# Expert weights in a ring of ten 2 MB units, read in 16 KB runs, with the gate-up product looping over its rows outside

**Profile.** One profiled execution on the slowest core, in us unless ns is written; L12 is line 12 of the kernel. 1 busy time (PEld: TensorE's weight loads), 2 busy tenths in 40 slices (PEclk: granted clock), 3 DMA queues, 4 the chain that ended last, 5 costly groups with the idle time before them and its releaser, 6 DMA issues.

```text
span 1353.0 us, 13178 instructions
## 1 busy us (share of the span) xinstructions
PE 1184.9 (88%) x5281; PEld 542.8 (40%) x5281; DVE 268.5 (20%) x712; ACT 123.1 (9%) x246; POOL 5.0 (0%) x10
## 2 busy tenths in 40 slices
PE   6999999898979797888888797979797979797987
PEld 6768885533323232323232333333333333333333
DVE  2124312314111111111111111212020202120123
ACT  1014400100101010000000000000000000000012
POOL 1000000000000000000000000000000000000000
PEclk9999999798989898989899989999898989898989
DMA  9633367499999999999999999999999999999930
GB/s 345 258 125 125 125 257 260 156 351 367 387 354 387 377 387 384 387 369 387 378 387 381 387 368 387 378 387 363 387 378 372 387 363 387 361 387 360 388 131 31
DMA packets 217318, 444.21 MB, mean 328 GB/s; under 512 B 6432, under 2 KB 8752, under 8 KB 217168
## 3 DMA queue, kind: packets, MB, share of 16 engines
q1 hardware_dynamic: 217120, 443.36, 89.4%
q10 hardware_dynamic: 144, 0.52, 0.1%
q0 software_dynamic: 32, 0.01, 0.0%
HBM read 442.83 MB, written 1.05 MB: 328 GB/s over the span
## 4 chain that ended last, share of the span: by engine, by line
PE 81%; DMA 16%; ACT 1%; issue 1%; DVE 1%; SPq 1%; DVEq 0%
PE bank L1315 33%; PE bank L1324 19%; DMA down_slot<-in_w_down 15%; PE bank L1143 10%; PE bank L1317 4%; PE bank L1342 2%; PE bank L1151 2%; PE bank L1488 2%; PE bank L1260 2%; PE bank L1336 1%; ACT gates L577 1%; PE bank L1465 1%; PE bank L1132 1%; SPq L470 1%; DMA h<-in_x 0%
## 5 line engine op out<-in xcount | busy, mean ns | idle before, releaser
L1315 PE MATMUL bank<-slot,gates 128*64 128x512 f32 x2048 | 451.0, 593 | 0.1
L1324 PE MATMUL bank<-down_slot,gates 128*64 128x512 f32 x992 | 255.3, 674 | 129.4 <-DMA down_slot<-in_w_down 117.4
L1315 PEld LDWEIGHTS bank<-slot,gates 128*64 128x64 f32 x2048 | 143.2, 137 | 288.0 <-issue 287.7
L1324 PEld LDWEIGHTS bank<-down_slot,gates 128*64 128x64 f32 x992 | 77.4, 155 | 296.3 <-issue 164.6
L1143 PE MATMUL bank<-xnT,slot 128*128 128x256 f32 x512 | 111.4, 379 | 1.3 <-DVE xnT L776 1.3
L999 DVE COPY branches<-bank 128x512 f32<-128x512 f32 x32 | 22.1, 692 | 424.0 <-PE bank L1324 410.4
L954 DVE TENSOR_SCALAR xnT<-bank 128x256 f32<-128x256 f32 x64 | 27.2, 424 | 385.7 <-PE bank L1317 385.7
L1143 PEld LDWEIGHTS bank<-xnT,slot 128*128 128x128 f32 x512 | 97.0, 190 | 15.4 <-issue 2.5
L678 ACT ACTIVATE xnT<-xnT 128x256 f32<-128x256 f32 x64 | 26.6, 416 | 774.4 <-DVE xnT L954 774.4
L1342 PE MATMUL bank<-branches,small 128*128 128x512 f32 x128 | 63.4, 618 | 9.0 <-DVE small L992 8.1
L1307 PEld LDWEIGHTS bank<-xnT,gates 128*128 128x128 f32 x512 | 60.9, 198 | 13.6 <-issue 13.6
(11 more groups left out here) (197 smaller groups left out, 476.6 us busy)
## 6 DMA issues: line engine op xcount, KB each, us to landing
slot<-in_w_gate_up SPq DMA_DIRECT2D x96, 2048.0 KB, 17.3
down_slot<-in_w_down SPq DMA_DIRECT2D x62, 2048.0 KB, 12.7
slot<-in_w_gate_up SPq DMA_DIRECT2D x64, 1024.0 KB, 14.5
slot<-in_w_merge_gate SPq DMA_DIRECT2D x2, 4096.0 KB, 13.8
slot<-in_w_in SPq DMA_DIRECT2D x3, 2048.0 KB, 15.4
slot<-in_w_in SPq DMA_DIRECT2D x1, 4096.0 KB, 24.0
slot<-in_w_branch SPq DMA_DIRECT2D x1, 4096.0 KB, 12.7
slot<-in_w_out SPq DMA_DIRECT2D x1, 4096.0 KB, 22.1
```

Of the source, the lines that this page charges most:

```text
L1315: mm(b[c, :], stationary[:, k, c], w[half][:, k], start=(k == 0), stop=False, skip_group_check=True)
L1324: last = mm(b[c, :], actT[:, k, c], w[half][:, k], start=(k == 0), stop=(k == FT - 1), skip_group_check=True)
```

**Timings so far.**

| what | before |
|---|---|
| median of three runs | 1352.47 us |
| span of the profiled execution | 1353.0 us |
| PE busy | 1184.9 us (88%) |
| DVE busy, ACT busy | 268.5 us, 123.1 us |
| DMA over the span | 444.21 MB, mean 328 GB/s |
| DMA packets | 217318, of which 217168 under 8 KB |
| gate-up product, L1315 | 451.0 us busy |
| down product, L1324 | 255.3 us busy |
| PE waiting at L1324 for the down weights | 117.4 us in 15 waits |
| gather, L1307 (matrix products) | 63.7 us busy |

**Computes.**

```python
def moe_block(hn, w_router, b_router, w_gate_up, b_gate_up, w_down, b_down):
    ...
    logits = (xf @ w_router + b_router).astype(jnp.float32)
    top_val, top_idx = lax.top_k(logits, TOP_K)          # 4 of 32
    top_w = jax.nn.softmax(top_val, axis=-1)
    ...
    def expert_block(args):
        xb, e = args
        gu = xb @ w_gate_up[e] + b_gate_up[e]            # (.., 1024) @ (1024, 2048)
        glu = jnp.minimum(gu[:, ::2], SWIGLU_LIMIT)
        lin = jnp.clip(gu[:, 1::2], -SWIGLU_LIMIT, SWIGLU_LIMIT)
        act = glu * jax.nn.sigmoid(SWIGLU_ALPHA * glu) * (lin + 1.0)
        return act @ w_down[e] + b_down[e]               # (.., 1024) @ (1024, 1024)
```

**Change tried.** The five 4 MB weight tiles become a ring of ten units of 2 MB. A pair has 12 units: four steps of gate-up with one unit for each expert, then two steps of down. A gate-up unit holds 256 rows of the weights in full width, two neighbouring rows on a partition, so that each partition reads one run of 16 KB; a down unit holds 512 rows, four neighbouring rows on a partition, 16 KB too. Because partition p now holds rows 2p and 2p+1 (or 4p to 4p+3), the gather takes its columns with a stride of two and the activations are transposed with a stride of four. Gate-up accumulates into four banks at once, with the loop over inputs outside and that over output chunks inside; its bias products come first. A unit is loaded again as soon as the step that read it is done. The scatter of a pair comes whole, behind the next pair's gate-up. The loops over pairs are unrolled, and the transposes of p stand behind the loop.

```diff
-        gu_slot = [halves(s) for s in slot]
-        dn_slot = halves(down_slot)
+        ring = [t[:, 4096 * n:4096 * (n + 1)] for t in slot + [down_slot] for n in range(2)]
...
+        dn_runs = a["w_down"][0].rearrange("e (q p j) n -> e p q (j n)", p=P, j=2 * ROWS)
+        gu_runs = a["w_gate_up"][0].rearrange("e (m p j) n -> e p m (j n)", p=P, j=ROWS)
...
+            def load_unit(u):
+
+                p, step, half = u // UNITS_PER_PAIR, u % UNITS_PER_PAIR // 2, u % 2
+                e = 2 * p + half
+                rows_of = gu_runs[e][:, step] if step < GU_STEPS else dn_runs[e][:, step - GU_STEPS]
+                sp.dma_start(ring[u % RING], rows_of).then_inc(ld_unit[u % RING], 16)
...
+            for u in range(RING, N_UNITS):
+                ring_used(sp, u - RING)
+                load_unit(u)
...
+            def by_rows(k):
+                return slice(ROWS * P * (k // ROWS) + k % ROWS, ROWS * P * (k // ROWS + 1), ROWS)
+
+            def bias(b, n, cols):
+
+                c32 = slice(E * n, E * (n + 1))
+                for c in cols:
+                    mm(b[c, :], ind[c32, c], bgu[c32, :], start=True, stop=False, skip_group_check=True)
...
+            def gate_up_pair(p):
...
+                def piece(n, m, j):
+                    for half, c in enumerate(AB):
+                        w = ring[(u0 + 2 * m + half) % RING]
+                        last = mm(bank[4 + n][c, :], xg[:, ROWS * m + j, c], w[:, 2 * FF * j + CHUNK * n:2 * FF * j + CHUNK * (n + 1)],
+                                  start=False, stop=(m == GU_STEPS - 1 and j == ROWS - 1), skip_group_check=True)
+                    return last
+
+                pe.wait_ge(ind_made, p + 1)
+                if p:
+                    pe.wait_ge(y_saved, DN * p)
                 pe.wait_ge(xg_saved, 2 * p + 2)
...
+                for half, c in enumerate(AB):
+                    for n in range(GU):
+                        bias(bank[4 + n], n, [c])
+                for m in range(GU_STEPS):
+                    for half in range(2):
+                        ring_landed(pe, u0 + 2 * m + half)
+                    if m < GU_STEPS - 1:
+                        for j in range(ROWS):
+                            for n in range(GU):
+                                last = piece(n, m, j)
+                        last.then_inc(unit_used, 1)
+                for n in range(GU):
+                    for j in range(ROWS):
+                        last = piece(n, GU_STEPS - 1, j)
+                    last.then_inc(gu_done, 1)
+
+            def act_transposes(p, n):
+
+                pe.wait_ge(act_made, GU * p + 2 * (n + 1))
+                for j in range(4):
+                    last = nc.tensor.transpose(bank[4 + n][:, j * P:(j + 1) * P], act[:, 512 * n + j:512 * (n + 1):4], ident)
+                last.then_inc(at_done, 1)
...
+            for p in range(PAIRS):
+                gate_up_pair(p)
+                if p:
+                    scatter_pair(p - 1)
+                else:
+                    begin_output()
+                act_transposes(p, 0)
+                act_transposes(p, 1)
+                down_pair(p)
+                if p + 1 < PAIRS:
+                    pe.wait_ge(hot_made, p + 2)
+                    pe.wait_ge(ct_saved, p + 1)
+                    gather(gather_done, (4, 5), by_rows)
+            scatter_pair(PAIRS - 1).then_inc(job_pe, 1)
```

More of the change, by code:

```diff
@@ L48 @@
 DN = D // CHUNK
-SPLIT = 2
-STEPS = 4
+ROWS = 2
+UNITS_PER_PAIR = 12
+RING = 10
+GU_STEPS = 4
+DN_STEPS = 2
 SLOTS = 64
 PAIRS = E // 2
+N_UNITS = PAIRS * UNITS_PER_PAIR
 ROUNDS = 2
@@ L221, in halves @@
             return [s[:, 4096 * n:4096 * (n + 1)].rearrange("p (k n) -> p k n", k=KT) for n in range(2)]
-        gu_slot = [halves(s) for s in slot]
-        dn_slot = halves(down_slot)
+        job_gu = halves(slot[0]) + halves(slot[3])
+        job_dn = halves(down_slot)
+        ring = [t[:, 4096 * n:4096 * (n + 1)] for t in slot + [down_slot] for n in range(2)]
         h = h_t[:, :].rearrange("p (t n) -> p t n", t=TT)
@@ L317, in build @@
         combT = small[:, 0:T]
-        gl = mo(512)
-        ex = mo(256)
+        gl = mo(1024)
+        glu = [gl[:, 512 * b:512 * b + 256] for b in range(2)]
+        ex = [gl[:, 512 * b + 256:512 * b + 512] for b in range(2)]
         posm = mo(2 * E).rearrange("p (t e) -> p t e", t=TT)
@@ L372, in build @@
         jobs_made = sem("jobs_made")
[L373 to L377, removed]
+        ld_unit = [sem(f"unit_loaded{n}") for n in range(RING)]
+        unit_used = sem("unit_used")
         gu_done = sem("gate_up_done")
@@ L410, in build, with ring_landed, ring_used @@
         tok = lambda t: slice(t * P, (t + 1) * P)
+        def ring_landed(eng, u):
+            eng.wait_ge(ld_unit[u % RING], 16 * (u // RING + 1))
+        def ring_used(eng, u):
+            p, step = u // UNITS_PER_PAIR, u % UNITS_PER_PAIR // 2
+            early = GU_STEPS + DN_STEPS - 2
+            if step < GU_STEPS - 1:
+                eng.wait_ge(unit_used, early * p + step + 1)
+            elif step == GU_STEPS - 1:
+                eng.wait_ge(gu_done, GU * (p + 1))
+            elif step < GU_STEPS + DN_STEPS - 1:
+                eng.wait_ge(unit_used, early * p + step)
+            else:
+                eng.wait_ge(dn_done, DN * (p + 1))
         def unit_ready(eng, name):
@@ L450, in _ @@
             sp.dma_start(W[2], w_br).then_inc(ld["branch"], 16)
[L452 to L470, removed]
+            def load_unit(u):
[3 more added lines that the diff above has]
+                sp.dma_start(ring[u % RING], rows_of).then_inc(ld_unit[u % RING], 16)
             unit_ready(sp, "ga3")
-            load_gate_up(0, 0)
+            for u in range(0, 2):
+                load_unit(u)
             unit_ready(sp, "gb3")
-            load_gate_up(1, 0)
+            for u in range(2, 4):
+                load_unit(u)
             unit_ready(sp, "fo1")
@@ L478, in _ @@
             sp.dma_start(W[3], rows(a["w_out"][0])).then_inc(ld["out"], 16)
-            load_down(0, 0)
+            for u in range(8, 10):
+                load_unit(u)
             unit_ready(sp, "pr7")
             sp.dma_start(gain_ffn, a["ffn_norm"].to_broadcast([P, D])).then_inc(ld["gain_ffn"], 16)
-            load_gate_up(2, 0)
+            for u in range(4, 6):
+                load_unit(u)
             sp.wait_ge(s_zero, 5)
@@ L485, in _ @@
             unit_ready(sp, "out3")
[L486 to L508, removed]
@@ L511, in _ @@
[L511 to L524, removed]
@@ L526, in _ @@
-            sp.wait_ge(gu_done, GU * last + 2)
+            for u in range(6, 8):
+                load_unit(u)
+            for u in range(RING, N_UNITS):
+                ring_used(sp, u - RING)
+                load_unit(u)
+            ring_used(sp, N_UNITS - RING + 1)
             sp.dma_start(prow, a["p"][0, 0].rearrange("(t p) n -> p t n", p=P)).then_inc(ld_tail["p"], 16)
+            sp.dma_start(wpp, a["w_ple_proj"][0].rearrange("(k p) n -> p k n", p=P)).then_inc(ld_tail["ple_proj"], 16)
@@ L528, in _ @@
             sp.dma_start(gain_ple, a["ple_norm"].to_broadcast([P, D])).then_inc(ld_tail["gain_ple"], 16)
-            sp.dma_start(wpp, a["w_ple_proj"][0].rearrange("(k p) n -> p k n", p=P)).then_inc(ld_tail["ple_proj"], 16)
-            sp.wait_ge(gu_done, GU * last + 3)
-            load_down(1, E - 2, gu_slot[2], ld_last_dn)
+            ring_used(sp, N_UNITS - RING + 3)
             for n in range(2):
                 c = slice(512 * n, 512 * (n + 1))
-                sp.dma_start(W[0][:, :, c], rows(a["w_ple_gate"][0])[:, :, c]).then_inc(ld_tail[f"ple_gate{n}"], 16)
+                sp.dma_start(W[2][:, :, c], rows(a["w_ple_gate"][0])[:, :, c]).then_inc(ld_tail[f"ple_gate{n}"], 16)
@@ L669, in save_gathered @@
             def save_gathered(p):
-                for n, b in enumerate((7, 4)):
+                for n in range(2):
                     actE.wait_ge(gather_done, 2 * p + (n + 1))
[L673 to L690, removed]
-                    save_gathered(p + 1)
-                else:
-                    actE.wait_ge(p_transposed, 1)
-                    copy(pT, bank[4][:, :].rearrange("p (k n) -> p k n", k=2)).then_inc(pT_saved, 1)
@@ L696, in _, with sigmoid @@
[L696 to L700, removed]
+                    copy(xg[:, 4 * n:4 * n + 4], bank[4 + n][:, :].rearrange("p (k s) -> p k s", k=4)).then_inc(xg_saved, 1)
+            def sigmoid(p, n):
+                actE.wait_ge(clipped, GU * p + (n + 1))
+                if GU * p + n >= 2:
+                    actE.wait_ge(act_made, GU * p + n - 1)
+                nc.scalar.activation(ex[n % 2], glu[n % 2], ACT.Sigmoid, scale=ALPHA).then_inc(sig_done, 1)
@@ new lines, in save_activations @@
+            def save_activations(p, n):
+                actE.wait_ge(at_done, 2 * p + (n + 1))
+                copy(actT[:, 4 * n:4 * n + 4], bank[4 + n][:, :].rearrange("p (k s) -> p k s", k=4)).then_inc(at_saved, 1)
```

(153 more changed lines are left out.)

81 lines of the change are left out of this document (16 added, 65 removed).

**Effect.** New time over old: 0.9066, so faster.

The kernel after took 1227.16 us (median of four runs, 1226.07 to 1227.58), against 1353.62 us for the kernel before on the same chip: a ratio of 0.9066, 95% interval 0.9047 to 0.9085.

The account below looks back on a forecast made before the run. Transfers and TensorE, nearly level, were taken to bound the expert loop together at 61.5 us a pair. 1352 us less 58 for 15 pairs, plus 2 at the end, gave 1296, rounded to 1295 us; range 1266 to 1326.

Parts of the forecast that it names:

- The transfers are saturated, and a longer run carries more: Expert loop: DMA full at 387 GB/s, share 1.05; runs of 16 KB instead of 2 KB should raise the rate.
- 25.2 MB at 403 GB/s need 62.4 us, at an estimated 410 to 415 some 61 us: Transfer time of one pair's weights in the expert loop with longer runs, against 65.0 us at 387 GB/s.
- TensorE needs 59 to 63 us: TensorE's time per pair after the change, with exposed copy and joints, strided gather and reordered bias; just below or level with transfers.
- the exposed joints: Per pair on TensorE: copy of gathered tokens, some 1.5 us, plus SwiGLU and transposes at the joint to down, 2 us.
- the 56 us that the sum began with: TensorE's pair without the down-weight wait and slow second product: about 65.4 - 7.8 - 2 us.
- 61.5 us a pair: Expected length of a pair in the expert loop, set by transfers and TensorE together, against 65.4 us before.
- 15 pairs save: Gain over the expert loop: 15 pairs at 3.9 us each, 58 us.
- The end keeps its length, with 2 us more: Behind the expert loop: length unchanged, except 2 us more for the transposes of p.
- It ends slower if joints, bias and strides add 12 us: Failure case: 12 us or more on TensorE's 56 and a lower clock give 68 us a pair, near 1385 us; chance 0.05.

**Why the prediction was wrong.**

The forecast was 1295 us, 1266 to 1326; measured were 1227 us. The direction was right, and so was the idea that longer runs carry more and that the wait for the late down weights goes; the forecast gain, 57 us, was less than half of the measured 126. Two steps failed: the transfer time of a pair was put at 61 us and was 58.8, and the gain was counted from steady pairs alone.

**The main cause.** The kernel is 126 us faster because its weights now come at 428 GB/s in place of 380, and that takes two things together: packets of 16 KB, and an order of loads that keeps the queue full. The kernel before had two limits nearly level. One is the transfers: with the new ring and order kept, but packets of 2 KB, the weights go at 387 GB/s, 65.0 us a pair, and the kernel takes 1322 us. The other is the single slot for the down weights: with the old order kept, but weights moved in 16 KB, a pair takes 64.8 us, TensorE waits 6.4 us of them for down weights asked for late, the queue runs dry while TensorE is at a down product (290 and 316 GB/s in windows there, 393 over 400 us), and the kernel takes 1328 us. With both limits lifted a pair takes 58.8 us and the kernel 1227. Against 1354 us that is 32 us for the ring alone, 26 us for the long runs alone, and 127 us for both: some 68 us belong to neither. In the ring the packet size alone is worth 95 us (1322 to 1227), and it is the transfer rate that gives them: 387 against 428 GB/s, over the 382 MB that follow the ten units filled ahead, is 986 against 892 us.

**"The transfers are saturated, and a longer run carries more": right.** The kernel before moved 387 GB/s in full windows, and in the ring 2 KB packets moved 387 GB/s over 400 us, whether they lay side by side in HBM and apart in SBUF (1322 us) or the other way round (1319 us).

**"25.2 MB at 403 GB/s need 62.4 us, at an estimated 410 to 415 some 61 us": mis-sized.** It was 428 GB/s and 58.8 us. The 403 GB/s came from a window in which 4 KB rows and 2 KB runs were in flight together, by all signs a mean of two rates; with the 2 KB part gone the same window shows 424. The rates fit a fixed cost for each packet. An engine at 387/16 GB/s takes 84.7 ns for 2 KB, one at 428/16 takes 612 ns for 16 KB; the line through both has 9.3 ns a packet and 27.2 GB/s without it, or 435 GB/s in all. For 8 and 4 KB it gives 422 and 410, and the ring with its rows in order, which reads runs of 8 and 4 KB, showed 421 to 424 and 408 to 409, and took 1248.6 us where the line gave 1248. The 435 GB/s of the line stand in the Trainium skill too, "DMA: Bandwidth & Descriptors", section "Where 436 GB/s comes from", which puts the ceiling of the 16 ports at 435.2 GB/s; 428 GB/s in this trace lies just under it. Single windows of 10 us went to 439, but the 30 us around them had 425, so they say nothing against it. The line is a fit; what in a packet costs the 9.3 ns no run shows.

**"TensorE needs 59 to 63 us": mis-sized.** It needs 52.83 us, as the first pairs show. The bias was put at -2 to +3 us beside its old 4.1 us a pair (four times 1.03) and takes 1.12: each chunk's product now takes only its own 32 rows, and the trace shows 16 instructions in about the time of four before. The Trainium skill, "TensorE: Matmul & The Clock Gate", section "Why this matters for your kernels", has products of 32 rows on different row groups running concurrently, a factor of 3.07 for four; 4.1 to 1.12 us is the same effect and with a factor of 3.7 larger here. The strided gather costs 0.2 us and not 1 to 3, the exposed joints 1.1 us and not 3.5; and the 56 us that the sum began with still held 1.3 us a pair of old joints (20.1 us in 32 short waits of the kernel before). The forecast's own terms, with -2 to +3 us for the bias, reach from 58.5 to 65.5 us and not 59 to 63. TensorE has only to stay below 58.8 us: with the bias products made four times over, 2.6 us more in each pair and 41 in all, the kernel took 1230 us. Had it needed the 59 to 63 us forecast, it would by this sum have hidden part of the faster transfers; no run tested that.

**"61.5 us a pair": the result of the two, 2.7 us too long.** Against 65.4 us, 15 pairs then save 58 us; with 58.8 us they save 99.

**"15 pairs save": the step that left out the rest.** The whole loop got 126 us shorter, 27 more than the steady period explains. A steady period says nothing about the units filled before the loop begins. In the kernel after, TensorE waits for no weights before 484 us, and its first four pairs take 52.8 us each on what is already there: 4 x 6 = 24 of the 27 us. The first pairs of the kernel before, 66 to 68 us each, were no shorter than its later ones. Put as bytes: the transfers start on the 382 MB at 266 us in both kernels; after, they run through at 428 GB/s. Before, the wait for the down slot came in every pair but the last, and the rate swung between 351 and 388 GB/s, 380 from 600 to 1000 us. Bytes over rate, with the rate that was measured, comes near the end: 266 us + 382 MB / 428 GB/s = 1158 us, and the last down product began at 1166 us.

**"The end keeps its length, with 2 us more": nearly.** From the end of the last down product to the end of the kernel it was 54.1 us and is 51.3 us.

**"It ends slower if joints, bias and strides add 12 us": did not come.** Joints and stride cost some 1.3 us, and the bias gave 3 us back. (At 68 us a pair the forecast's own sum gives 1352 + 15 x 2.6 + 2 = 1393 us and not the 1385 stated.)

The terms add up: 41 us more than forecast from the period (2.7 x 15), 27 from the rest of the loop, 5 from the end, 73 in all. The distance of 1295 to 1227 is 68. Of the other 5, some 2 are that the profiled spans lie 128.7 us apart and the medians 126.5; the rest is that 1296 was rounded to 1295 and that the median of the kernel before is 1353.6 and not 1352.5.

**What to carry to other kernels.**

Where transfers bind, work out the end as the moment at which they start in earnest plus bytes over rate, and take the rate by the size of a packet from a full window of one kind of load, not from a mixture. A faster rate is only worth what the schedule can keep queued: ask in the same breath which buffer is asked for late, since here each half alone gave 26 and 32 us and both gave 127. Here the 0.2 us a pair that a strided gather costs TensorE bought 21 us: with rows in order, in runs of 8 and 4 KB, the kernel took 1248.6 us, and in runs of 16 KB 1227.2. And count apart the first pairs, which live on what was loaded ahead.

**What the runs showed of the hardware that I had not expected.**

In the kernel after, which uses one core, 425 to 429 GB/s came from HBM in every slice from 275 to 1163 us, almost 890 us on end. The Trainium skill, "HBM Reference", section "Specifications (TRN2)", states that a core streaming alone measures about 425 GB/s, well above its share of some 358 when both stream; this trace agrees with the first, and no run here shows the second.

Against packets of 16 KB at 428 GB/s, 2 KB packets cost 10% of the rate (387 GB/s), and 4 KB packets still 4 to 5% (408 to 409).

With long runs in the old order, a wait of 6.4 us in a pair cost TensorE 2.9 us more behind it: 10.02 us for a down product in place of 7.09, with the granted clock at 0.50 around such a wait. In the kernel after the 23 waits for gate-up weights are 1.0 to 3.2 us each; behind 15 of them the product still took 7.09 us, behind seven 8.4 to 8.8, and behind the longest 10.01.
